# Layer 0's opening reordered: conditioning weights loaded ahead of the tokens, projection groups between the tile turns, conditioning sums one slot later

## The edit

The four chunks of conditioning weights get buffers of their own and are asked for as chunk 0, chunk 1, x, chunk 2, ctx, chunk 3, ahead of the projection's weights; ScalarE, between its roots, copies their products. The first two tiles are turned before chunk 3 is multiplied; each later tile g+2 is turned ahead of the projection's group g of the first slot. Of the eight scalings of a tile ScalarE keeps four and VectorE does four, between the pieces of the first slot's split (tiles 0 to 2) and ahead of the second's (3 to 5). The warming matmuls between the turns go. In the four-slot projection the pieces of unit u move to slot u+1 (behind its split) and its sums to slot u+2, so that TensorE's sums of unit 2, the pieces of unit 3 and its sums stand behind the last slot.

```diff
--- before.py
+++ after.py
@@ -215,6 +215,10 @@
         ctx_loaded = signal("ctx_loaded")
         c_loaded = signal("c_loaded")
         bias_loaded = signal("bias_loaded")
+        ada_loaded = [signal(f"ada_loaded{c}") for c in range(4)]
+        mod_made = signal("mod_made")
+        mod_copied = signal("mod_copied")
+        half_placed = signal("half_placed")
         sil_ready = signal("sil_ready")
         bias_turned = signal("bias_turned")
         mod_turned = signal("mod_turned")
@@ -315,7 +319,7 @@
                     for d in issue(sp, s, s):
                         d.then_inc(ring_full[s].sem, 16)
 
-        def gemm(G, mms, evac, depth, split=None, join=True, ready=None, loads=None, macs=None, behind=None, between=None, pieced=None):
+        def gemm(G, mms, evac, depth, split=None, join=True, ready=None, loads=None, macs=None, behind=None, between=None, pieced=None, beside=None):
 
 
 
@@ -355,8 +359,8 @@
                                     ready(pe, g)
                                 if between:
                                     between(pe, (i * 2 + s) * G + g)
-                                if macs and g == (2 if G == 3 else 1):
-                                    macs.pe(pe, i * 2 + s - 1)
+                                if macs and g == (2 if pieced else 1):
+                                    macs.pe(pe, i * 2 + s - (1 if pieced else 2))
 
                                 pe.wait_ge(evac_done.sem, i * (2 * G) + evac_done.n + s * G + g + 1 - depth)
                                 unit = (i * 2 + s,) if pieced else ()
@@ -386,8 +390,12 @@
                                 if name[s] is None:
                                     continue
                                 one = cst[:, 1:2].to_broadcast([P, cols[s] // pieces])
+                                if beside:
+                                    beside(eng, i * 2 + s, 0)
                                 eng.wait_ge(ring_full[s].sem, i * (16 * parts) + ring_full[s].n + 16 * parts)
                                 for q in range(pieces):
+                                    if beside and q:
+                                        beside(eng, i * 2 + s, q)
                                     piece = slice(q * cols[s] // pieces, (q + 1) * cols[s] // pieces)
                                     w, h = ring[s][:, piece], hi[s][:, piece]
                                     if scale[s] is not None:
@@ -403,8 +411,8 @@
                                     eng.tensor_tensor(LO[s][:, piece], w, h.bitcast(F32),
                                                       ALU.subtract).then_inc(w_split[s].sem, 1)
                                 if macs and name[s] == "vector":
-                                    macs.take(eng, i * 2 + s - 1)
-                                    macs.pieces(eng, i * 2 + s, 0, 4)
+                                    macs.take(eng, i * 2 + s - 2)
+                                    macs.pieces(eng, i * 2 + s - 1, 0, 4)
                                 if behind:
                                     behind(eng, i * 2 + s)
                         loop(n, body)
@@ -426,6 +434,7 @@
 
 
         MODROW = U[0:2, 6 * D:8 * D]
+        ADA_W = [view(at, KD, 512) for at in (8448, 12544, 16640, 0)]
         BIAS = view(8 * D, DEPTH, P)
         sil = stat[:, 16:32].rearrange("p (k c) -> p k c", c=2)
 
@@ -438,9 +447,14 @@
                     for l in range(DEPTH):
                         sp.dma_start(BIAS[0:6 * KD, l, :], A["b_ada"][l].rearrange("(j p) -> j p", p=P)
                                      ).then_inc(bias_loaded.sem, 16)
-                    sp.dma_start(X[:, 0:XT, :], A["x"].rearrange("a (t p) d -> p (a t) d", p=P)).then_inc(x_loaded.sem, 16)
+                    for c in range(4):
+                        if c == 2:
+                            sp.dma_start(X[:, 0:XT, :], A["x"].rearrange("a (t p) d -> p (a t) d", p=P)).then_inc(x_loaded.sem, 16)
+                        if c == 3:
+                            sp.dma_start(X[:, XT:NT, :], A["ctx"].rearrange("a (t p) d -> p (a t) d", p=P)
+                                         ).then_inc(ctx_loaded.sem, 16)
+                        sp.dma_start(ADA_W[c], rows(A["w_ada"][0])[:, :, c * 512:(c + 1) * 512]).then_inc(ada_loaded[c].sem, 16)
                     first_loads(sp, lambda s: None)
-                    sp.dma_start(X[:, XT:NT, :], A["ctx"].rearrange("a (t p) d -> p (a t) d", p=P)).then_inc(ctx_loaded.sem, 16)
                     sp.dma_start(rope[:, :, :], A["rope"].rearrange("(t p) c -> p t c", p=P)).then_inc(loaded.sem, 16)
 
                 @b.scalar
@@ -468,7 +482,7 @@
             for sg in credited:
                 sg.n += CREDIT
 
-        def ada_first():
+        def ada_biases():
 
             with block(False) as b:
                 @b.tensor
@@ -478,7 +492,6 @@
                         last = pe.transpose(ps[:, 7, l * 6 * KD:(l + 1) * 6 * KD], BIAS[0:6 * KD, l, :],
                                             ident[0:6 * KD, 0:6 * KD])
                     last.then_inc(bias_turned.sem, 1)
-                    pe.wait_ge(sil_ready.sem, 1)
 
                 @b.vector
                 def _(dve):
@@ -490,23 +503,27 @@
                             last = dve.tensor_scalar(modc[:, :, js, c], turned[:, :, js], float(part % 3 == 1), None, ALU.add)
                     dve_chain.link(dve, last)
 
-            def mms(s, g, d):
-                return [(5 + d, 512, [(sil[:, k, :], slot(s, KD, 512)[:, k, :]) for k in range(KD)])]
-
-            def evac(b, n):
-                @b.vector
-                def _(dve):
-                    for c in range(n):
-                        dve.wait_ge(mm_done.sem, mm_done.n + c + 1)
-                        dve.tensor_copy(MODROW[:, c * 512:(c + 1) * 512], ps[0:2, 5 + c % 2, :]).then_inc(evac_done.sem, 1)
-            gemm(1, mms, evac, 2, None, False)
+        def ada_first(p):
+
             with block(False) as b:
                 @b.tensor
                 def _(pe):
-                    pe.wait_ge(evac_done.sem, evac_done.n)
-                    for j in range(2 * KD):
-                        t = pe.transpose(ps[:, 7, 2 * j:2 * j + 2], MODROW[:, j * P:(j + 1) * P], ident[0:2, 0:2])
-                    t.then_inc(mod_turned.sem, 1)
+                    pe.wait_ge(sil_ready.sem, 1)
+                    for c in range(4):
+                        if c == 3:
+                            for t in range(2):
+                                turn_tile(pe, p, t, XNS[:, t, :], 2 * t)
+                            pe.wait_ge(mod_copied.sem, 1)
+                        pe.wait_ge(ada_loaded[c].sem, 16)
+                        for k in range(KD):
+                            last = pe.matmul(ps[0:2, 4 + c % 3, :], sil[:, k, :], ADA_W[c][:, k, :], start=(k == 0),
+                                             stop=(k == KD - 1))
+                        last.then_inc(mod_made.sem, 1)
+                    for c in range(4):
+                        pe.wait_ge(mod_copied.sem, c + 1)
+                        for j in range(4 * c, 4 * c + 4):
+                            last = pe.transpose(ps[:, 7, 2 * j:2 * j + 2], MODROW[:, j * P:(j + 1) * P], ident[0:2, 0:2])
+                    last.then_inc(mod_turned.sem, 1)
 
                 @b.vector
                 def _(dve):
@@ -724,12 +741,12 @@
                 last = pe.transpose(ps[:, bank + k // 4, k % 4 * P:(k % 4 + 1) * P], xn[:, k * P:(k + 1) * P], ident[:, :])
             last.then_inc(turn_done.sem, 1)
 
-        def place_tile(act, p, l, part, t, bank):
+        def place_tile(act, p, l, part, t, bank, n=KD):
 
             who = 0 if t < XT else 1
             tokens = slice(t * P, (t + 1) * P)
             act.wait_ge(turn_done.sem, p.turned + t + 1)
-            for k in range(KD):
+            for k in range(n):
                 last = act.activation(HT[:, k, tokens], ps[:, bank + k // 4, k % 4 * P:(k % 4 + 1) * P], ACT.Identity,
                                       scale=modc[:, l, (part + 1) * KD + k, who:who + 1],
                                       bias=modc[:, l, part * KD + k, who:who + 1])
@@ -761,10 +778,12 @@
             sp.wait_ge(hi_ready.sem, p.hi + NT)
             sp.dma_start(hi_d, HT_HI[:, :, :].bitcast(F32)).then_inc(hi_stored.sem, 16)
 
-        XNS = view(0, NT, D)
+        XNS = view(27984, NT, D)
+        HALF = KD // 2
 
         def first_ht():
             p = tile_pass(NT, NT)
+            ada_biases()
             with block(False) as b:
                 @b.vector
                 def _(dve):
@@ -779,27 +798,29 @@
 
                 @b.scalar
                 def _(act):
+                    def copied(c):
+                        act.wait_ge(mod_made.sem, c + 1)
+                        act.activation(MODROW[:, c * 512:(c + 1) * 512], ps[0:2, 4 + c % 3, :], ACT.Copy).then_inc(mod_copied.sem, 1)
+
+                    copied(0)
                     for t in range(NT):
                         root(act, p, t, t)
```

(52 more changed lines are left out.)

## What the kernel has to compute

```python
mod_x = (silu(c) @ w_ada[l] + b_ada[l])          # w_ada[l]: 1024 x 6144
mod_c = (silu(c_ctx) @ w_ada[l] + b_ada[l])
sh1, sc1, g1, sh2, sc2, g2 = split(mod_x, 6)     # csh1, csc1, ... from mod_c
h_x = layer_norm(x)   * (1 + sc1)  + sh1         # 512 tokens
h_c = layer_norm(ctx) * (1 + csc1) + csh1        # 256 tokens
p_x = h_x @ w_in[l];  p_c = h_c @ w_in[l]        # first 544 columns (keys and values), then 1280 more
# Fourier mixing, two attentions, gates, MLP; layer 1; then a second block
```

## Baseline

| | |
|---|---|
| median of 3 runs | 3363.75 us (3356.29 to 3363.81) |
| profiled execution | 3365.51 us, span 3363.4 us |
| busy | TensorE 93%, VectorE 61%, ScalarE 31%, GpSimd 30% |
| 0 to 20 us of the span | TensorE busy 4.57 us |
| 20 to 60 us | TensorE 17.37 and 17.83 of each 20 us |
| 120 to 140 us | TensorE 13.61 us, granted clock 0.83 |

### Profiler output for the unedited kernel

The page is one execution under the profiler, slowest core; times in us unless marked ns, Lnnn a source line. Parts: engine busy times, 40 slices in busy tenths (PEclk is TensorE's granted clock), DMA queues, the critical chain, the costliest instruction groups (busy, mean ns, idle before and its releaser), DMA issues.

```text
span 3363.4 us, 39969 instructions
## 1 busy us (share of the span) xinstructions
PE 3128.1 (93%) x16104; PEld 2546.6 (76%) x16104; DVE 2041.9 (61%) x3032; ACT 1026.4 (31%) x1799; POOL 1008.7 (30%) x754
## 2 busy tenths in 40 slices
PE   7999989999999999989899998899999997889898
PEld 4986767888488888879676675588879886777676
DVE  4566876555665545482687554666665856767354
ACT  3124773000231111131367201322222135421352
POOL 1003776552210000010088575200001235531262
PEclk9999999999999999999999999899999999999999
DMA  6411003333222121123101566132213310112100
GB/s 207 158 54 29 11 29 101 107 107 116 106 76 76 50 76 53 73 61 140 30 1 38 142 172 204 50 117 100 100 51 94 110 51 1 51 64 102 51 1 26
DMA packets 206359, 267.86 MB, mean 80 GB/s; under 512 B 29296, under 2 KB 133696, under 8 KB 205536
## 3 DMA queue, kind: packets, MB, share of 16 engines
q1 hardware_dynamic: 204096, 265.30, 24.5%
q10 hardware_dynamic: 2080, 0.01, 0.0%
HBM read 254.65 MB, written 10.52 MB: 79 GB/s over the span
## 4 chain that ended last, share of the span: by engine, by line
PE 39%; DVE 6%; POOL 2%; ACT 2%; issue 2%; DMA 1%; SPq 0%; DVEq 0%; POOLq 0%
PE ps L373 14%; PE ps L2018 5%; PE ps L2028 4%; PE ps L2508 2%; PE ps L1336 2%; PE ps L1800 1%; PE ps L1319 1%; PE ps L715 1%; PE ps L1289 1%; PE ps L1101 1%; PE ps L2839 1%; POOL p_lo L3041 1%; PE ps L3195 0%; PE ps L3147 0%; DVE w_lo L403 0%
## 5 line engine op out<-in xcount | busy, mean ns | idle before, releaser
L757 POOL TENSOR_TENSOR ht_lo<-HT,ht_hi 128x1024 fp32r<-128x1024 f32 x28 | 68.9, 2461 | 1075.5 <-DVE X L710 630.1
L2018 PE MATMUL ps<-ht_hi,w_hi 128*128 128x512 f32 (+1 forms) x832 | 287.3, 345 | 18.2 <-POOL ht_lo L757 9.8
L2018 PE MATMUL ps<-ht_lo,w_hi 128*128 128x512 f32 (+1 forms) x832 | 286.0, 344 | 0.0
L2018 PE MATMUL ps<-ht_hi,w_lo 128*128 128x512 f32 (+1 forms) x832 | 285.9, 344 | 0.0
L2028 PE MATMUL ps<-w_hi,a_hi 128*128 128x512 f32 x640 | 252.1, 394 | 4.3 <-DVE a_lo L2143 4.3
L2028 PE MATMUL ps<-w_lo,a_hi 128*128 128x512 f32 x640 | 251.0, 392 | 0.0
L2028 PE MATMUL ps<-w_hi,a_lo 128*128 128x512 f32 x640 | 250.9, 392 | 0.0
L373 PE MATMUL ps<-w_lo,ht_hi 128*128 128x320 f32 (+2 forms) x800 | 244.6, 306 | 0.0
L1504 POOL TENSOR_TENSOR p_lo<-ring,p_hi 128x512 fp32r<-128x512 f32 x156 | 200.3, 1296 | 87.5 <-DVE p_hi L1459 65.2
L595 DVE SCALAR_TENSOR_TENSOR U<-U,stat 128x512 f32<-128x512 f32 x224 | 218.6, 976 | 12.2 <-DMA U<-w_ada_dram 2.4
L373 PE MATMUL ps<-gate_ht_hi,gate_w_hi 128*128 128x512 f32 (+1 forms) x576 | 212.6, 369 | 12.1 <-POOL w_lo L1686 6.4
(11 more groups left out here) (429 smaller groups left out, 8357.9 us busy)
## 6 DMA issues: line engine op xcount, KB each, us to landing
ring<-w_dram SPq DMA_DIRECT2D x30, 2048.0 KB, 7.8
U<-w_ada_dram SPq DMA_DIRECT2D x80, 512.0 KB, 3.7
ring<-w_in_dram SPq DMA_DIRECT2D x48, 512.0 KB, 6.5
ring<-w_in_dram SPq DMA_DIRECT2D x8, 1280.0 KB, 5.9
ring<-a_w_in_dram SPq DMA_DIRECT2D x8, 1280.0 KB, 6.5
ring<-w_ada_dram SPq DMA_DIRECT2D x4, 2048.0 KB, 10.8
hi_scratch<-ht_hi SPq DMA_DIRECT2D x2, 3072.0 KB, 9.1
gate_ht_hi<-hi_scratch SPq DMA_DIRECT2D x8, 768.0 KB, 4.5
```

What stands on the lines that cost most here:

```text
L757: pool.tensor_tensor(HT_LO[:, :, tokens], HT[:, :, tokens], HT_HI[:, :, tokens].bitcast(F32), ALU.subtract).then_inc(ht_ready.sem, 1)
L2018: last = pe.matmul(ps[:, g % 4, 0:c1 - c0], lhsT, rhs, start=(k + j == 0), stop=(k == KD - 1 and j == 2))
```

## Forecast, written ahead of the run

The prediction took the change to act on the first 204 us, a chain through TensorE. Its terms, 10 + 9 - 15 - 2, gave 2 to 3 us gained: 3361 us, range 3350 to 3370.

## Timing with the edit

The kernel needs nearly the same time, 0.19% more.

| | before | after |
|---|---|---|
| median of 11 runs | 3363.37 us (3356.29 to 3366.91) | 3368.77 us (3365.53 to 3373.79) |
| profiled execution, span | 3363.4 us | 3368.2 us |
| TensorE, share of the span | 93% | 93% |

The changed kernel takes 1.0019 times as long (95% interval 1.0011 to 1.0027): slower by 5 to 6 us, within 0.3%, inside the range and on the other side of the forecast.

A forecast was written before the change was run, and what follows sets the result against it.

The forecast's parts named there:

- 12.7 plus handovers, about 15 us given back behind the last slot: End of the 320-column projection: unit 3's pieces (12.7 us), handovers and low-clock sums delay the Fourier stage; about 15 us lost.
- A new stall of about 1 to 4 us at the fourth slot: 320-column projection: the queue asks for fourth-slot weights behind conditioning loads waiting for unit 1's pieces; 2 us in the sum.
- 8 to 14 us from the opening: Opening: modulation ready near 45 us, groups from about 50, keys' and values' projection ends 8 to 14 us sooner; 10 taken.
- Later stages only shift: Behind the first 204 us: the change acts only on that chain through TensorE, and later stages merely move in time.
- About 9 us at the second slot: First slots of the 320-column projection: splitting ahead of unit 0's pieces removes TensorE's standstill and half clock; about 9 us gained.
- strongest way to the other side: Opening gains only 5 us as VectorE collides with GpSimd's low parts; fourth slot stalls 5 us, low clock behind; about 3370 us.

## Afterwards

### Why the prediction was wrong

The forecast was 3361 us, 2 to 3 us faster; measured were 3368.8 us against 3363.4, 5 to 6 us slower. The sum had four terms: 10 us gained in the opening, 9 at the second slot of the next projection, 15 lost behind its last slot and 2 at its fourth. Up to the start of the Fourier stage the two traces differ by 8.8 us, and by terms, from ScalarE's copies and VectorE's rows:

| term | forecast, us | measured, us |
|---|---|---|
| opening, to the end of the 272-column projection | -10 | -5.3 (103.23 to 97.91) |
| standstill at the second slot of the 320-column projection | -9 | -8.9 (12.39 to 3.52 from copy to copy) |
| a sum of 1.78 us that leaves the slots for the end | none | -1.8 |
| standstill at the fourth slot | +2 | +8.1 (11.58 less 3.52) |
| behind the last slot | +15 | +16.7 (1.8 to 18.5) |
| gated stage of layer 0 | none | -4.2 |

The main cause of the slower time is the conditioning sums one slot later in the four-slot projection: with them alone put back, all else as changed, the kernel took 3355.3 us, 13.4 us less than the changed kernel and 0.2% less than the one before. The forecast's terms for these sums come to 8 us lost (15 + 2 - 9), and the traces to 14.1 (16.7 + 8.1 - 8.9 - 1.8). The opening was to more than pay for that with 10 us, and gave 5.3.

- **"12.7 plus handovers, about 15 us given back behind the last slot": right in mechanism, near in size.** The last unit's pieces can begin only when TensorE has summed the unit before, which it does behind the projection: TensorE stood 13.1 us and summed for 3.6. With each sum moved into the slot before, ahead of its fifth group, that stretch shrank from 18.5 to 9.3 us and the kernel took 3354.0 us.
- **"A new stall of about 1 to 4 us at the fourth slot": the term that failed.** It was 8.1 us. That the queue asks for these weights behind conditioning loads that wait for VectorE was foreseen. But the slot was free at 140 us, the request left at 158.5, and it landed 9.1 us later where 6.0 is usual, 0.4 us behind another conditioning load: TensorE stood 6.2 us for the split. The other 1.9 us (8.1 less 6.2) we put down to the restart: the granted clock was 0.71 in the 5 us behind the standstill. The 2 us of the sum had no room for either. When the conditioning requests alone were moved one slot later, the request left at 140.0, this standstill went, 2.7 us came up at the third slot instead, and the kernel took 3362.8 us, the time of before.
- **"8 to 14 us from the opening": the second term that failed.** Modulation ready near 45 us and groups from near 50 came out (44.1 and 49.4). But the first group lasted 10.2 us: VectorE's four scalings of a tile (1.36 us) stood between the pieces of the split and pushed these into GpSimd's low parts, where a subtraction of 0.73 us took 2.79. TensorE waited three times, 3.5 us in all, and its granted clock was 0.5, its lower level of 1.2 GHz, from 50 to 60 us. With all scalings back on ScalarE the split was done at 47.9 us, the group took 5.1 us and the projection ended at 92.99 us, 10.2 us sooner than before the change: the forecast's 10 us were there, and the half that VectorE took over cost 4.9 of them. At nearly the same low clock the first group was 5.1 us shorter; the second took 3.9 us at the full clock instead of 5.8; a start 0.7 us later and a wait of 1.4 us for ScalarE make up the difference to 4.9. What a full clock alone would have given stays open: filler on TensorE kept the clock at 1.00 but took more time than the waits had.
- The Trainium skill ("SBUF — State Buffer", section "Who interferes with whom") states that a VectorE instruction with two SBUF inputs contends with a GpSimd instruction that reads SBUF, and that such contention is an exclusive lock. The trace agrees: GpSimd's low part began at 49.56 us, the subtraction at 49.70, the low part ended at 51.92, and 0.57 us later the subtraction was done, which takes 0.73 us alone.
- **"Later stages only shift": wrong, to the good.** The edited condition on the group of a sum acts in layer 0's gated stage too, where a sum now stands ahead of the third of six groups, and TensorE's idle time fell from 5.7 to 1.6 us. That line alone made the kernel before 4.5 us faster (0.9986, 0.9977 to 0.9995). By estimate, from the 8.8 us lost up to the Fourier stage, the change would have lost about 9 us without it.
- **"About 9 us at the second slot": right**, 8.9 us.

The range held in part by luck, because the errors of +6.1, +4.7 and +1.7 and those of -1.8 and -4.2 were partly opposed; the sign did not hold, since a sum of 2 to 3 us is smaller than three of its errors.

The prediction had named this outcome as its strongest way to the other side: an opening that gains only 5 us because VectorE's split and scalings collide with GpSimd's low parts, and a stall of 5 us with a low clock behind it at the fourth slot, about 3370 us. The opening gained 5.3 us through that collision, TensorE stood 6.2 us at the fourth slot, and the time was 3368.8 us. That the total came so near is luck in part, since the gated stage's 4.2 us stood in neither sum. The forecast itself knew the collision and the late request and priced them too low. Its size could be read ahead: in the trace of before a subtraction beside a low part takes 2.75 us.

### What to carry to other kernels

Putting a side job one slot later takes it out of the way of the next slot and lays it bare behind the last one; count what stands behind the last slot, and put the sum late in the next slot rather than early in the one after it (here 3354.0 us against 3368.8, though no clear gain over the old order's 3355.3). When the consumer of a buffer moves, move the requests in the queue that wait for it as well, or whatever stands behind them in the same queue comes late. And when a shared helper's condition is rewritten, look through all its callers: 4.5 us of this change's gains came from a stage that its description does not name.

### What the runs showed of the hardware

Not only a VectorE subtraction of two tensors is held up by GpSimd's subtraction: so is a cast of one tensor from float32 to rounded float32 (0.43 us for 128x544), which took 1.71 us in the changed kernel and 2.58 us with the scalings on ScalarE, each time begun while one of GpSimd's low parts ran. A float32 multiplication by the 128x128 identity took 0.24 us of TensorE at the full clock (12 in 2.84 us, two records each), so that fillers have to be counted by their rows.
